# Host-side layout of the weights, one contiguous run for each partition, and w_in in five blocks

**Profiler page.** One profiled execution on the slowest core, in us unless ns is written; L12 is line 12 of the kernel. 1 busy time (PEld: TensorE's weight loads), 2 busy tenths in 40 slices (PEclk: granted clock), 3 DMA queues, 4 the chain that ended last, 5 costly groups with the idle time before them and its releaser, 6 DMA issues.

```text
span 828.4 us, 16541 instructions; the slowest of 8 cores (819.3 to 828.4 us)
## 1 busy us (share of the span) xinstructions
PE 756.6 (91%) x6614; PEld 528.8 (64%) x6667; DVE 431.4 (52%) x952; ACT 364.4 (44%) x867; POOL 158.9 (19%) x234
## 2 busy tenths in 40 slices
PE   1849687989899999999999979999999999999996
PEld 1538466677769867777878867767844444444442
DVE  1616685857774878688774566513324233331211
ACT  3515765567764677768575356412311010110101
POOL 8314223331233131122223200100001010000000
PEclk9869898999999999999999999999999999999999
DMA  9999996352632242222114995994266646353411
GB/s 154 177 167 185 160 200 129 64 104 59 135 78 90 63 98 89 67 90 101 67 40 117 183 185 158 267 209 99 73 191 228 234 150 245 135 202 128 178 52 51
DMA packets 42923, 111.87 MB, mean 135 GB/s; under 512 B 3515, under 2 KB 7871, under 8 KB 40782
## 3 DMA queue, kind: packets, MB, share of 16 engines
q1 hardware_dynamic: 23198, 67.55, 26.7%
q0 software_dynamic: 14960, 26.22, 21.9%
q10 hardware_dynamic: 4688, 17.04, 5.7%
HBM read 97.72 MB, written 39.65 MB: 166 GB/s over the span
## 4 chain that ended last, share of the span: by engine, by line
PE 66%; DMA 18%; DVE 7%; ACT 4%; issue 2%; POOL 1%; another core or an unknown queue 1%; DVEq 0%; POOLq 0%; SPq 0%; ACTq 0%
PE B L427 64%; DMA wuq<-w_in 6%; DMA aTd<-ast 4%; DMA wdn<-w_down 2%; DMA xdn<-w_down 2%; PE B L430 2%; DMA C0b<-sC 2%; DMA interB<-mrd 1%; ACT xn L424 1%; DVE rows L679 1%; DVE mixh L436 1%; DVE xt L433 1%; DVE ast L433 1%; DMA mrd<-tt 1%
## 5 line engine op out<-in xcount | busy, mean ns | idle before, releaser
L427 PE MATMUL B<-xn2T,wup 128*128 128x256 bf16 (+1 forms) x2304 | 247.2, 265 | 3.5 <-ACT rr L424 1.2
L427 PEld LDWEIGHTS B<-xn2T,wup 128*128 128x128 bf16 x2304 | 204.7, 98 | 28.4 <-ACT rr L424 1.5
L427 PE MATMUL B<-wdn,aTl 128*128 128x512 bf16 (+1 forms) x930 | 209.1, 379 | 2.2 <-DMA xdn<-w_down 0.9
L427 PEld LDWEIGHTS B<-wdn,aTl 128*128 128x128 bf16 (+1 forms) x952 | 93.0, 99 | 110.9 <-DMA xdn<-w_down 0.9
L433 DVE TENSOR_TENSOR ast<-rr 128x512 bf16<-128x512 f32 x132 | 97.0, 735 | 94.1 <-ACT rr L424 70.3
L424 ACT ACTIVATE rr<-B 128x512 f32<-128x512 f32 x132 | 78.2, 592 | 115.2 <-PE B L427 89.3
L433 DVE TENSOR_TENSOR xt<-xt,B 128x512 f32<-128x512 f32 (+1 forms) x68 | 46.4, 682 | 157.3 <-PE B L427 157.2
L424 ACT ACTIVATE junk<-xt 128x1024 bf16<-128x1024 f32 (+1 forms) x17 | 18.0, 1057 | 197.0 <-DVE xt L433 197.0
L427 PE MATMUL B<-xnT,wuq 128*128 128x128 bf16 (+2 forms) x1088 | 68.6, 224 | 16.2 <-DMA wuq<-w_in 11.0
L427 PEld LDWEIGHTS B<-xnT,wuq 128*128 128x128 bf16 x1088 | 65.0, 102 | 19.1 <-DMA wuq<-w_in 11.2
L427 PE MATMUL B<-w_out_sb,mixT 128*128 128x512 bf16 (+1 forms) x258 | 59.5, 379 | 3.2 <-ACT R L424 1.8
(11 more groups left out here) (190 smaller groups left out, 888.9 us busy)
## 6 DMA issues: line engine op xcount, KB each, us to landing
aTd<-ast SPq DMA_DIRECT2D x32, 512.0 KB, 4.1
aTl<-aTd SPq DMA_DIRECT2D x16, 1024.0 KB, 6.3
xt<-xp SPq DMA_DIRECT2D x16, 512.0 KB, 5.3
wup<-w_up POOLq DMA_DIRECT2D x8, 1024.0 KB, 54.5
x2d<-xt SPq DMA_DIRECT2D x16, 512.0 KB, 4.2
xt<-x2d SPq DMA_DIRECT2D x16, 512.0 KB, 4.2
yp<-xt ACTq DMA_DIRECT2D x16, 512.0 KB, 3.5
wdn<-w_down POOLq DMA_DIRECT2D x7, 1024.0 KB, 17.0
```

The source lines that it names most:

```text
L427: return lambda: nc.tensor.matmul(out, lhsT=lhsT, rhs=rhs, start=start, stop=stop)
```

**Old kernel.**

| what | value |
|---|---|
| time before, median of 3 | 829.77 us (829.67 to 831.74) |
| the profiled execution's own time | 829.47 us |
| its span on the slowest core | 828.4 us (cores: 819.3 to 828.4) |
| TensorE matmul busy | 756.6 us (91%) |
| VectorE, ScalarE, GpSimd busy | 431.4, 364.4, 158.9 us |
| software queue (weights): packets, MB | 14960, 26.22 |
| HBM read, written | 97.72 MB, 39.65 MB |

**Reference program.**

```python
def block(x, pool_ctx, pos, run_mlstm, norm1, w_in, b_gate, w_pool, pool_scale, head_gain, w_out,
          norm2, w_up, w_down):
    u, q, k, v, o, ig, lf = mixer_inputs(x, norm1, w_in, b_gate)   # rmsnorm(x) @ w_in, 2568 columns
    u_ext = jnp.concatenate([pool_ctx.astype(u.dtype), u], axis=1)
    pool_out = pool_mix(u_ext, pos, w_pool, pool_scale)            # moving means of 2, 4, 8, 16 rows
    h, mstate = run_mlstm(q, k, v, ig, lf)                         # chunked linear attention, 4 heads
    x = x + mixer_output(pool_out, h, o, head_gain, w_out, x.dtype)
    x = x + channel_mixer(x, norm2, w_up, w_down)                  # relu(x @ w_up)**2 @ w_down, 4096 wide
    return x, u_ext[:, -POOL_CTX:], mstate
```

**Change tried.** The host hands each weight over in blocks of 128 partitions by 4096 float32, so that what one partition gets of a block is one run of 16 KB; one DMA moves one block, and the scheduler counts 128 descriptors for it where it counted 512 or 1024. w_in comes in five blocks with an SBUF tensor and a key each, in the order o, k, v, q, u. The gate weights get a small buffer of their own (wg), and the gates wait for that alone. The scheduler's rate for the software queue goes from 320e3 to 360e3 bytes per us. The copy of old rows of the pooling state inside DRAM (pool_s) waits for a later key, and a few loads of small tensors and x tiles wait for other blocks of w_in than before.

```diff
-    SW_RATE = 320e3
+    SW_RATE = 360e3
...
-    w_in = din("w_in", [D, INC])
+    w_in = din("w_in", [5, 128, 4096])
...
-        wuq = sb("wuq", [128, 8, 1024], BF16); wkv = sb("wkv", [128, 8, 1024], BF16)
...
-        wo = sb("wo", [128, 8 * GO + 96], BF16)
+        wu, wq, wk, wv, wo = [sb(nm, [128, 8, 512], BF16) for nm in ('wu', 'wq', 'wk', 'wv', 'wo')]
+        wg = sb("wg", [128, 8 * GW + 96], BF16)
...
-        def wblk2(t, c0, key, prio):
-            for h2 in range(2):
-                DMA(prio, 'pool', t[:, 4 * h2:4 * h2 + 4, :], w_in.rearrange("(k p) c -> p k c", p=128)[:, 4 * h2:4 * h2 + 4, c0:c0 + 1024],
-                    [], ['%s%d' % (key, h2)], 'L%s%d' % (key, h2), 2048e3)
-        wblk(wo3, 2048, 512, 'wo', 1)
-        wblk2(wkv, 1024, 'wkv', 2)
-        wblk2(wuq, 0, 'wuq', 4)
+        for i, (t, key, blk) in enumerate(((wo, 'wo', 4), (wk, 'wk', 2), (wv, 'wv', 3), (wq, 'wq', 1), (wu, 'wu', 0))):
+            DMA(1 + i, 'pool', flat(t[:, :, :]), w_in[blk], [], [key], 'L' + key, 2048e3, 128)
...
-        DMA(20, 'sp', wps[:], w_pool[:, :, :], ['wkv1'], ['wps'], 'wps', 256e3)
+        DMA(20, 'sp', wps[:], w_pool[:, :, :], ['wq'], ['wps'], 'wps', 256e3)
...
-        DMA(2000, 'sp', pool_s[:, 0:11, :], spool[:, 4:15, :], ['wup31'], ['o_pool_s'], 'pool_s', 360e3)
...
-                DMA(50 + blk, 'pool', w_up_sb[blk][:, 4 * h2:4 * h2 + 4, :], w_up_v[:, 4 * h2:4 * h2 + 4, blk * 1024:(blk + 1) * 1024],
-                    [], ['wup%d%d' % (blk, h2)], 'Lwup%d%d' % (blk, h2), 2048e3)
+                DMA(50 + blk, 'pool', flat(w_up_sb[blk][:, 4 * h2:4 * h2 + 4, :]), w_up[2 * blk + h2],
+                    [], ['wup%d%d' % (blk, h2)], 'Lwup%d%d' % (blk, h2), 2048e3, 128)
...
-            P(pr, [mm(B[b][:, 0:n], wo[:, k * GO + 512:k * GO + 640], X[:, k, 0:n], k == 0, k == 7) for k in range(8)],
-              [xk, 'wog', 'wo'], [bk(b)] + list(mark), 8 * mm_cost(n))
+            P(pr, [mm(B[b][:, 0:n], wg[:, k * GW:k * GW + 128], X[:, k, 0:n], k == 0, k == 7) for k in range(8)],
+              [xk, 'wg'], [bk(b)] + list(mark), 8 * mm_cost(n))
...
-        XAFTER = {2: ['wkv0'], 3: ['wuq0'], 4: ['wout0']}
+        XAFTER = {2: ['wo'], 3: ['wk'], 4: ['wq']}
...
+        DMA(2000, 'sp', pool_s[:, 0:11, :], spool[:, 4:15, :], ['nk8'], ['o_pool_s'], 'pool_s', 360e3)
...
-            DMA(1650 + u, 'pool', t[:], w_dn_v[:, 4 * u:4 * u + 4, :], ['wdn%d' % (u - 2)] if u > 1 else [], ['wdn%d' % u], 'Lwdn%d' % u, 2048e3)
+            DMA(1650 + u, 'pool', flat(t[:, :, :]), w_down[u], ['wdn%d' % (u - 2)] if u > 1 else [], ['wdn%d' % u], 'Lwdn%d' % u, 2048e3, 128)
```

More of the change, by code:

```diff
@@ L367, in build @@
     early = din("early", [128, 128]); gcols = din("gcols", [128, 20]); rowin = din("rowin", [4, 18])
-    w_in = din("w_in", [D, INC])
+    w_in = din("w_in", [5, 128, 4096])
     w_pool = din("w_pool", [128, 4, 128])
-    head_gain = din("head_gain", [512]); w_out = din("w_out", [D, D])
-    w_up = din("w_up", [D, DFF]); w_down = din("w_down", [DFF, D]); norm_f = din("norm_f", [D])
+    head_gain = din("head_gain", [512]); w_out = din("w_out", [2, 128, 4096])
+    w_up = din("w_up", [8, 128, 4096]); w_down = din("w_down", [8, 128, 4096]); norm_f = din("norm_f", [D])
     yp = dout("yp", [SEQ, D]); ys = dout("ys", [64, D])
@@ L447, in gtt @@
             return lambda: nc.gpsimd.tensor_tensor(out=out, in0=in0, in1=in1, op=op)
-        GO = 548
-        wuq = sb("wuq", [128, 8, 1024], BF16); wkv = sb("wkv", [128, 8, 1024], BF16)
-        del pl.span["wuq"], pl.span["wkv"]
-        for nm in ('wuq', 'wkv'):
-            for h2 in range(2):
-                pl.place('%s%d' % (nm, h2), t_off[nm][0] + 8192 * h2, t_off[nm][0] + 8192 * h2 + 8192)
-        WUQ = ['wuq0', 'wuq1']; WKV = ['wkv0', 'wkv1']
-        wu = wuq[:, :, 0:512]; wq = wuq[:, :, 512:1024]; wk = wkv[:, :, 0:512]; wv = wkv[:, :, 512:1024]
-        wo = sb("wo", [128, 8 * GO + 96], BF16)
-        wo3 = wo[:, 0:8 * GO].rearrange("p (k c) -> p k c", c=GO)
+        GW = 36
+        wu, wq, wk, wv, wo = [sb(nm, [128, 8, 512], BF16) for nm in ('wu', 'wq', 'wk', 'wv', 'wo')]
+        wg = sb("wg", [128, 8 * GW + 96], BF16)
+        wg3 = wg[:, 0:8 * GW].rearrange("p (k c) -> p k c", c=GW)
         w_out_sb = sb("w_out_sb", [128, 8, D], BF16)
@@ L548, in build @@
         pl.split('xt0', 'xt0m')
-        pl.place('wog', *pl.span['wo'])
-        pl.split('wo', 'wog')
         DMA(0, 'sp', xt[0][64:80, :], meta[:, :], [], ['xt0m'], 'meta', 64e3)
@@ L564, in build @@
         asel(0, ident_bf[:], [[-1, 128]], ALU.is_equal, 0, 1, 'ident_bf', 0.3)
-        memset(0, wo3[:, :, 512:GO], 0.0, 'wog', 0.3)
-        memset(0, wo[:, 8 * GO:8 * GO + 96], 0.0, 'wog', 0.2, R=['wog'])
+        memset(0, wg[:], 0.0, 'wg', 0.3)
         for i in range(2):
             memset(0, R3[i][:], 0.0, 'R3%d' % i, 0.2)
-        def wblk(t, c0, n, key, prio):
-            DMA(prio, 'pool', t[:, :, 0:n], w_in.rearrange("(k p) c -> p k c", p=128)[:, :, c0:c0 + n], [], [key], 'L' + key, 1024 * n * 4, 1024)
-        def wblk2(t, c0, key, prio):
-            for h2 in range(2):
-                DMA(prio, 'pool', t[:, 4 * h2:4 * h2 + 4, :], w_in.rearrange("(k p) c -> p k c", p=128)[:, 4 * h2:4 * h2 + 4, c0:c0 + 1024],
-                    [], ['%s%d' % (key, h2)], 'L%s%d' % (key, h2), 2048e3)
-        wblk(wo3, 2048, 512, 'wo', 1)
-        wblk2(wkv, 1024, 'wkv', 2)
-        wblk2(wuq, 0, 'wuq', 4)
+        flat = lambda t: t.rearrange("p k c -> p (k c)")
+        for i, (t, key, blk) in enumerate(((wo, 'wo', 4), (wk, 'wk', 2), (wv, 'wv', 3), (wq, 'wq', 1), (wu, 'wu', 0))):
+            DMA(1 + i, 'pool', flat(t[:, :, :]), w_in[blk], [], [key], 'L' + key, 2048e3, 128)
         memset(6, ident_f[:], 1.0, 'ident_f', 0.3)
@@ L608, in build @@
             G(20, gtt(ap, ap, ident_f[0:64, 0:64], ALU.subtract), ['bandu', 'ident_f'], ['bandu'], 0.3)
-        DMA(20, 'sp', wps[:], w_pool[:, :, :], ['wkv1'], ['wps'], 'wps', 256e3)
+        DMA(20, 'sp', wps[:], w_pool[:, :, :], ['wq'], ['wps'], 'wps', 256e3)
         G(20, lambda: nc.gpsimd.tensor_copy(out=w_pool_sb[:], in_=wps[:]), ['wps'], ['w_pool_sb'], 1.0)
-        DMA(21, 'sp', hgB[:], head_gain.partition_broadcast(128), ['wkv1'], ['hgB'], 'hgB', 256e3)
-        DMA(22, 'sp', spt0[:], spool.rearrange("j i c -> (j i) c")[0:128, :], ['wuq0'], ['spt0'], 'spt0', 256e3)
-        DMA(22, 'sp', spt1[:], spool.rearrange("j i c -> (j i) c")[128:240, :], ['wuq0'], ['spt1'], 'spt1', 230e3)
-        DMA(2000, 'sp', pool_s[:, 0:11, :], spool[:, 4:15, :], ['wup31'], ['o_pool_s'], 'pool_s', 360e3)
-        V(1, vcp(wo3[:, :, 512:516], gates_f[:, :, 0:4]), ['earl', 'wog'], ['wog'], 0.2)
-        V(1, vcp(wo3[:, :, 544:548], gates_f[:, :, 4:8]), ['earl', 'wog'], ['wog'], 0.2)
+        DMA(21, 'sp', hgB[:], head_gain.partition_broadcast(128), ['wq'], ['hgB'], 'hgB', 256e3)
+        DMA(22, 'sp', spt0[:], spool.rearrange("j i c -> (j i) c")[0:128, :], ['wu'], ['spt0'], 'spt0', 256e3)
+        DMA(22, 'sp', spt1[:], spool.rearrange("j i c -> (j i) c")[128:240, :], ['wu'], ['spt1'], 'spt1', 230e3)
+        V(1, vcp(wg3[:, :, 0:4], gates_f[:, :, 0:4]), ['earl', 'wg'], ['wg'], 0.2)
+        V(1, vcp(wg3[:, :, 32:36], gates_f[:, :, 4:8]), ['earl', 'wg'], ['wg'], 0.2)
         for h2 in range(2):
@@ L621, in build @@
             pl.place(key, o0, o0 + 8192)
-            DMA(41 + h2, 'pool', w_out_sb[:, 4 * h2:4 * h2 + 4, :], w_out.rearrange("(k p) c -> p k c", p=128)[:, 4 * h2:4 * h2 + 4, :],
-                [], [key], 'L' + key, 2048e3)
+            DMA(41 + h2, 'pool', flat(w_out_sb[:, 4 * h2:4 * h2 + 4, :]), w_out[h2],
+                [], [key], 'L' + key, 2048e3, 128)
         WOUT = ['wout0', 'wout1']
         del pl.span['w_out_sb']
-        w_up_v = w_up.rearrange("(k p) f -> p k f", p=128)
         for blk in range(4):
             for h2 in range(2):
-                DMA(50 + blk, 'pool', w_up_sb[blk][:, 4 * h2:4 * h2 + 4, :], w_up_v[:, 4 * h2:4 * h2 + 4, blk * 1024:(blk + 1) * 1024],
-                    [], ['wup%d%d' % (blk, h2)], 'Lwup%d%d' % (blk, h2), 2048e3)
+                DMA(50 + blk, 'pool', flat(w_up_sb[blk][:, 4 * h2:4 * h2 + 4, :]), w_up[2 * blk + h2],
+                    [], ['wup%d%d' % (blk, h2)], 'Lwup%d%d' % (blk, h2), 2048e3, 128)
         XF, LF, FF, AA, MM = range(5)
@@ L726, in front_sp @@
             DMA(900, 'sp', m_s[:, :], msr[:, :], ['msr'], ['o_m_s'], 'm_s', 4e3)
-            b = fm(pr, wk, WKV, X, xk, 0, n)
+            b = fm(pr, wk, ['wk'], X, xk, 0, n)
             Bv = B[b][:].rearrange("p (h t) -> p h t", h=4)
             V(pr, vcp(kTs[:], Bv[:, :, 0:n]), [bk(b)], ['kTs'], cV(4 * n))
-            b = tm(pr, lambda k: wv[:, k, :], WKV, X, xk, n)
+            b = tm(pr, lambda k: wv[:, k, :], ['wv'], X, xk, n)
             A(pr, act(vts_[:, :, 0:128], B[b][0:n, :].rearrange("p (h t) -> p h t", h=4), AF.Copy), [bk(b)], ['vts'], cA(512))
-            b = fm(pr, wu, WUQ, X, xk, 64, 16)
+            b = fm(pr, wu, ['wu'], X, xk, 64, 16)
```

(26 more changed lines are left out.)

**Predicted.** From about 160 us TensorE was taken to set the time. Of 17.4 us of early waiting 9 would go (5 by rate, 4 by order), plus 1 us later: 10 us less, about 820 us, range 808 to 832 us.

**After the run.** Slower: a run takes 3.6% more time than it did.

The change makes the kernel slower: 861.17 us median after against 830.75 us before in the same comparison, a ratio of 1.036 with a 95% interval of 1.032 to 1.040.

A forecast was written before the change was run, and what follows sets the result against it.

The forecast's parts named there:

- its sum: Whole kernel: 5 us by faster weights, 4 us by reordering, 1 us from later weights; 10 us less, about 820 us.
- a mere rival: First 140 us: longer weight packets delay small transfers, 3 us for each of four round trips; about 838 us; slower: chance 0.15.
- Rate: Until w_in's last block lands, roughly 47 us: longer packets speed the software queue by a tenth, saving about 5 us.
- Idle time taken from TensorE early shortens the kernel nearly one for one: TensorE, busy 96.6 of 100 us from 200 to 300 us, sets the time, so earlier idle time removed shortens the kernel.
- the forecast gain: Whole kernel: 10 us less, 9 of 17.4 us of early waiting plus 1 us from later weights.
- Order: Before 52 us: q no longer waits for a half shared with u and fills TensorE's hole; 4 us less waiting.
- four round trips: First 140 us: the transfers that fill interB, 10.5 us each; the slower case adds 3 us to each.

**Why the prediction was wrong.**

The main cause of the outcome is the length of the weight packets. Giving the kernel before nothing but 16 KB runs, with every instruction in its old place, took it from 828.63 to 855.24 us (ratio 1.031), most of the 1.036 of the whole change. The small transfers of SyncE's queue share the DMA engines with the weights, nearly packet for packet when both have work, and a weight packet now holds an engine for about 0.73 us instead of 0.22. So the first round trip of the gate rows through DRAM ended at 93 us instead of 61, and the loads of the decode pooling state took up to 35.5 us instead of 10.5. TensorE lost 27 us of work between 53 and 97 us (14.3 busy for 41.1), of which it had won 7 ahead of that. From 440 to 600 us it lost 11 us more (145.9 busy for 157.2), while stores of activations waited beside the packets of w_down.

For the first 160 us this was shown in the new order too. With the new blocks, buffers and keys and 512 descriptors counted for each load, cutting the 16 KB runs into runs of 4 KB and changing nothing else raised TensorE's work in them from 95.5 to 100.3 us (over eight cores) to 113.3 us on one core, where the kernel before has 113.9. The time did not come back, though: that kernel took 850.34 us (1.023, 1.015 to 1.031). On the same core TensorE lost 10 us between 440 and 600 us (147.2 busy for 157.2), where GpSimd made a mask only behind two loads of w_down and TensorE waited 9.6 us for the product that needs it. Long packets are enough for most of the loss, but the new order without them is no gain either.

The step of the prediction that failed is its sum. It counted early idle time as gain nearly one for one, 10 us in all, and put the delay of the small transfers at nothing, as a mere rival. Long runs for k, v, u and q alone gained nothing (0.9998), and long runs for these, w_out, w_up and w_down cost about 25 us.

Point by point:

- *Rate: the software queue gains a tenth, and w_in lands about 5 us earlier.* This was right as a statement on the queue. From 53 to 97 us the weights went at 6.20 MB in 0.844 of the engines' time, before 5.61 MB in 0.828, 8% more for the same time; with long runs for w_in alone wuq landed 5.7 us sooner.
- *Idle time taken from TensorE early shortens the kernel nearly one for one.* This was wrong, and it left nothing of the forecast gain. With long runs for w_in alone the wait for wuq fell by 6.2 us and the kernel stayed the same (0.9998, 0.998 to 1.0016). The work done early was missing later: what followed waited for the gate rows, which had not come sooner. A wait at the end of which another chain is about to hold the engine is worth only the distance to that chain.
- *Order: q fills the hole before 52 us, and the gates no longer wait for wo.* The hole was filled (13.0 busy of 13 us) and the wait for wo went away; neither shortened the kernel. Instead of 6.4 us for wo TensorE waited 9.9 us ahead of the gates for their normed input, and that waited for the 10 KB of norm gains (gvec), which took 19.1 us to land instead of 7.4. With the new blocks and buffers but packets as short as before, and the old count of descriptors, TensorE had done 113.3 us of work by 160 us on one core, before 113.9 on the same core.
- *Long packets might delay the small transfers, 3 us for each of four round trips, 838 us with a chance of 0.15 for slower.* The mechanism was the right one, but it stood in a rival and at nothing in the sum, and its size and its odds were off. In the first round trip the gate rows were read back (interB) in 33.1 us instead of 14.6, and written ahead of that (mrd) in 20.6 instead of 12.5. The 10.5 us that the 3 us were set beside are the reading half of a round trip alone, and four times 3 us on 830 us make 842 us, not 838. The rows at hand would have given the scale, if the queues take turns by packets. As an estimate, a packet of 0.20 us that gets four times as long makes each small packet wait up to 0.6 us more on its engine, and an x tile or an interB has 128 rows for 16 engines, eight turns each: about 5 us more for a transfer, and again for each transfer queued ahead of it. Between 37 and 46 us six transfers besides the gate rows went into that queue.
- *Nothing was said of the second phase.* Long runs for w_out and w_up alone cost 1.8%, all long runs 3.1%, w_in nothing; by subtraction w_down costs about 1.2%, and TensorE's busy time from 440 to 600 us was 146.6 to 149.9 us with all long runs, where it was 155.5 to 157.6 us before (cores with all matmuls in the trace).

Slower work is a small part of the 29 us: TensorE's busy time rose by about 2 us on the cores whose trace holds all matmuls. From 62 to 97 us, with TensorE empty for the first 12 us, the granted clock was 0.50 and 0.57, that is near 1.2 GHz, and the same matmuls on the decode pooling state (spt) took 421 ns each instead of 275, 5.2 us in all instead of 3.2.

What stays open: the share of the burst of w_up loads and of the new order in the kernel after. Counting 512 descriptors with long runs, which spreads the burst and moves other work too, gave 852.34 us (1.027, 1.024 to 1.031) beside 1.036 (1.032 to 1.040), so up to a per cent may be the burst. The loss from 440 to 600 us is put down to w_down's long packets in the old order, by subtraction; in the new order it stays with short ones, and no run tells the two apart there. With short packets and the count of 128 descriptors the order could not be timed, as GpSimd idled at its issues.

**What to carry to other kernels.**

Bytes per packet is a choice between throughput of a bulk stream and latency of everything that shares its engines. Where a stream of weights fills the DMA engines while a serial chain goes through DRAM in small transfers, read what one bulk packet holds an engine for, multiply it by the packets of the small transfer on one engine and by the transfers ahead of it in its queue, and set that beside the gain in rate. Where an early stall is shortened, look for what the engine would wait for next; only the time to that is won.

**What the runs showed that I had not expected.**

The DMA engines served the two queues nearly by packets, not by bytes: from 40 to 60 us 341 small beside 372 long ones, and SyncE's queue went from 1.47 to 0.71 MB. Short descriptors have a price of their own at the issue: with eight loads of w_up in a burst in 4 KB runs GpSimd idled 41 us before six of its issues, with 16 KB runs it issued all eight in 4.25 us. And a scheduler that counts fewer descriptors can then place other GpSimd work behind issues that will block. The trace of one core can mislead on work and waiting: the slowest core of the kernel before lacks 53 of 6667 matmuls, and read by itself it makes 6.9 us of the loss slower work, where complete traces show about 2.
